# Block one's attention: transposes and value products one piece later, and a last head that takes its queries and keys first

### Which function is being tuned?

```python
def dilated_attention_mixer(x, w_qkv, w_o, rel_bias):
    qkv = (x @ w_qkv).reshape(B, S, N_GROUPS, 3, HEADS_PER_GROUP, HEAD_DIM)
    for g in range(N_GROUPS):      # windows (128, 512, 2048), dilations (1, 4, 16)
        o, lse = dilated_group_attention(q, k, v, ...)   # banded softmax with bias
    alpha = jax.nn.softmax(jnp.stack(lses), axis=0)      # across the groups
    o = jnp.sum(alpha[..., None] * jnp.stack(outs), axis=0)
    return o.reshape(B, S, ATTN_OUT_WIDTH) @ w_o
```

### Which lines change?

In every head but the last, the logits' transposes of tiles 0, 1, 2 move from after pieces 5, 6, 7 to after pieces 6, 7, 8, and that of tile 3 goes after piece 0 of the next head. The value products follow one piece behind. The value matrices are transposed after pieces 2, 4 and 5. The far groups' value products come before the near ones and get a signal of their own, so that ACT can copy bank 6 out before the near ones are done. VectorE waits, tile by tile, for the previous head's transpose where it waited once for all four.

The last head takes its six query and key pieces first (the host orders the weights so), and its value pieces last. Its own logits of tiles 0, 1, 2 stand after pieces 6, 7, 8. Its transposes alternate between banks 5 and 4. The output projection's first step needs only heads up to a - 2 to be stored. The warming matmuls on bank 3 in this stage become 3 and 12 where there were 6.

```diff
-KINDS = [("v", 0), ("v", 1), ("v", 2), ("q", 0), ("k", 0), ("q", 1), ("k", 1), ("q", 2), ("k", 2)]
+VALUES_FIRST = [("v", 0), ("v", 1), ("v", 2), ("q", 0), ("k", 0), ("q", 1), ("k", 1), ("q", 2), ("k", 2)]
+VALUES_LAST = VALUES_FIRST[3:] + VALUES_FIRST[:3]
...
+def turn_bank(a, i):
+    return 4 if a == HEADS - 1 and i % 2 else 5
+
+
+def pe_turn_one(pe, c, a, i, free):
     pe.wait_ge(*c.s.normalized[a, i])
-    if t0_free:
-        pe.wait_ge(*t0_free)
+    if free:
+        pe.wait_ge(*free)
+    b = c.bank[turn_bank(a, i)]
     for j in range(1 if i == 0 else 0, 4):
-        m = pe.matmul(c.bank[5][:, j * P:j * P + P], c.logit[i][:, j * P:j * P + P], c.ident[:, :], is_transpose=True)
+        m = pe.matmul(b[:, j * P:j * P + P], c.logit[i][:, j * P:j * P + P], c.ident[:, :], is_transpose=True)
     c.s.turned.on(m, (a, i))
...
     if i == 0 and a:
         pe.wait_ge(*c.s.groups_added[a - 1])
     w, v = slice(i * P, i * P + P), c.v[s]
+    for g in (1, 2):
+        m = pe.matmul(c.bank[6][:, w], v[g][:, i, :], pt[:, (g + 1) * P:(g + 2) * P], start=g == 1, stop=g == 2, skip_group_check=True)
+    c.s.far_weighted.on(m, (a, i))
     near = range(1 if i == 0 else 0, 2)
     for j in near:
-        pe.matmul(c.bank[7][:, w], v[0][:, i - 1 + j, :], pt[:, j * P:j * P + P], start=j == near[0], stop=j == 1, skip_group_check=True)
-    for g in (1, 2):
-        m = pe.matmul(c.bank[6][:, w], v[g][:, i, :], pt[:, (g + 1) * P:(g + 2) * P], start=g == 1, stop=g == 2, skip_group_check=True)
+        m = pe.matmul(c.bank[7][:, w], v[0][:, i - 1 + j, :], pt[:, j * P:j * P + P], start=j == near[0], stop=j == 1, skip_group_check=True)
     c.s.weighted.on(m, (a, i))
+
+
+def pe_rows_one(pe, c, h, g, free):
+    pe.wait_ge(*c.s.evicted["qkv", 9 * h + kinds(h).index(("v", g))])
+    if free:
+        pe.wait_ge(*free)
+    for i in range(TT):
+        m = pe.matmul(c.bank[5][:, i * P:i * P + P], c.vt[g][:, i, :], c.ident[:, :], is_transpose=True)
+    c.s.rows_turned.on(m, ("attn", h, g))
 
 
 LOGIT_BANKS = (3, 4)
 LOGITS_AT = {0: 0, 1: 1, 2: 2, 3: 3}
-TURN_AT = {5: 0, 6: 1, 7: 2, 8: 3}
-VALUES_AT = {6: 0, 7: 1, 8: 2}
+TURN_AT = {6: 0, 7: 1, 8: 2}
+VALUES_AT = {7: 0, 8: 1}
+ROWS_AT = {2: 0, 4: 1, 5: 2}
+OWN_LOGITS_AT = {6: 0, 7: 1, 8: 2}
+OWN_ROWS_AT = {7: 0, 8: 1}
+
+
+def rows_at(h):
+    return OWN_ROWS_AT if h == HEADS - 1 else ROWS_AT
 
 
 def pe_attention_one(pe, c, z):
-    t0_free = None
+    free, last = None, HEADS - 1
     for h in range(HEADS):
         a = h - 1
         for j in range(9):
@@ -763,42 +790,47 @@
                 pe.wait_ge(*c.s.evicted["qkv", n - 3])
                 pe_project(pe, c, ("qkv", n), c.bank[j % 3][:, :], z.hi, z.lo)
             if h >= 2 and j == 0:
-                pe_values_one(pe, c, a - 1, 3)
+                pe_turn_one(pe, c, a - 1, 3, free)
+                free = c.s.turned_out["act", a - 1, 3]
+            if h and j in TURN_AT:
+                pe_turn_one(pe, c, a, TURN_AT[j], free)
+                free = c.s.turned_out["act", a, TURN_AT[j]]
             if h and j in LOGITS_AT:
                 pe_logits_one(pe, c, a, LOGITS_AT[j])
+            if h == last and j in OWN_LOGITS_AT:
+                pe_logits_one(pe, c, h, OWN_LOGITS_AT[j])
+            if h >= 2 and j in (0, 1):
+                pe_values_one(pe, c, a - 1, 2 + j)
             if h and j in VALUES_AT:
                 pe_values_one(pe, c, a, VALUES_AT[j])
-            if j in (2, 4, 6):
-                g = j // 2 - 1
-                pe.wait_ge(*c.s.evicted["qkv", 9 * h + g])
-                if t0_free:
-                    pe.wait_ge(*t0_free)
-                for i in range(TT):
-                    m = pe.matmul(c.bank[5][:, i * P:i * P + P], c.vt[g][:, i, :], c.ident[:, :], is_transpose=True)
-                c.s.rows_turned.on(m, ("attn", h, g))
-                t0_free = c.s.rows_out["attn", h, g]
-            if h and j in TURN_AT:
-                pe_turn_one(pe, c, a, TURN_AT[j], t0_free)
-                t0_free = c.s.turned_out["act", a, TURN_AT[j]]
-    a = HEADS - 1
-    pe_logits_one(pe, c, a, 0)
-    pe_logits_one(pe, c, a, 1)
+            if j in rows_at(h):
+                pe_rows_one(pe, c, h, rows_at(h)[j], free)
+                free = c.s.rows_out["attn", h, rows_at(h)[j]]
+    a = last
+    pieces = pe_together(pe, c, [("attn_out", n) for n in range(3)], [c.bank[j][:, :] for j in range(3)], c.oh, c.ol,
+                         lambda k: c.s.hi_done["attn_o", a - 2] if k == 0 else c.s.hi_done["attn_o", k] if k >= a - 1 else None,
+                         lambda k: c.s.stored["attn", a - 2] if k == 0 else c.s.stored["attn", k] if k >= a - 1 else None)
+    pe.wait_ge(*c.s.evicted["qkv", 9 * a + 8])
+    next(pieces)
+    pe_turn_one(pe, c, a - 1, 3, free)
+    pe_logits_one(pe, c, a, 3)
+    pe_values_one(pe, c, a - 1, 2)
+    pe_rows_one(pe, c, a, 2, c.s.turned_out["act", a - 1, 3])
+    next(pieces)
     pe_values_one(pe, c, a - 1, 3)
-    pieces = pe_together(pe, c, [("attn_out", n) for n in range(3)], [c.bank[j][:, :] for j in range(3)], c.oh, c.ol,
-                         lambda k: c.s.hi_done["attn_o", a - 1] if k == 0 else c.s.hi_done["attn_o", a] if k == DC - 1 else None,
-                         lambda k: c.s.stored["attn", a - 1] if k == 0 else c.s.stored["attn", a] if k == DC - 1 else None)
-    pe_logits_one(pe, c, a, 2)
-    next(pieces)
-    pe_logits_one(pe, c, a, 3)
     for _ in range(4):
         next(pieces)
-    for i in range(DIL):
-        pe_turn_one(pe, c, a, i, t0_free)
-        t0_free = c.s.turned_out["act", a, i]
-        if i < 2:
-            next(pieces)
-        pe_values_one(pe, c, a, i)
-    pe_warm(pe, c, 3, 6)
+    pe_turn_one(pe, c, a, 0, c.s.rows_out["attn", a, 2])
+    pe_turn_one(pe, c, a, 1, c.s.biased[a, 3])
+    next(pieces)
+    pe_values_one(pe, c, a, 0)
+    pe_turn_one(pe, c, a, 2, c.s.turned_out["act", a, 0])
+    pe_values_one(pe, c, a, 1)
+    pe_turn_one(pe, c, a, 3, c.s.turned_out["act", a, 1])
+    pe_values_one(pe, c, a, 2)
+    pe_warm(pe, c, 3, 3)
+    pe_values_one(pe, c, a, 3)
+    pe_warm(pe, c, 3, 12)
     for _ in pieces:
         pass
     pe_warm(pe, c, 3, 8)
...
+            if h >= 2 and j == 0:
+                act_turned_out_one(act, c, a - 1, 3)
+            if h and j in TURN_AT:
+                act_turned_out_one(act, c, a, TURN_AT[j])
             if h and j in LOGITS_AT:
                 act_exp_one(act, c, a, LOGITS_AT[j])
-            if h >= 2 and j == 0:
+            if h >= 2 and j == 1:
                 act_far_out(act, c, a - 1)
-            if h >= 2 and j == 1:
+            if h >= 2 and j == 2:
                 act_finish_one(act, c, a - 1)
             if h and j == 3:
                 act_move_near(act, c, a)
             if h and j == 4:
                 act_joint(act, c, a)
-            if j in (2, 4, 6):
-                g = j // 2 - 1
-                act.wait_ge(*c.s.rows_turned["attn", h, g])
-                c.s.rows_out.on(act.activation(c.v[h % 2][g][:, :, :].rearrange("p a b -> p (a b)"), c.bank[5][:, :], ACT.Copy), ("attn", h, g))
-            if h and j in TURN_AT:
-                act_turned_out_one(act, c, a, TURN_AT[j])
-    a = HEADS - 1
-    act_exp_one(act, c, a, 0)
-    act_far_out(act, c, a - 1)
-    act_exp_one(act, c, a, 1)
-    act_finish_one(act, c, a - 1)
-    act_exp_one(act, c, a, 2)
+            if j in rows_at(h):
+                act_rows_one(act, c, h, rows_at(h)[j])
+            if h == last and j in OWN_LOGITS_AT:
+                act_exp_one(act, c, h, OWN_LOGITS_AT[j])
+    a = last
+    act_turned_out_one(act, c, a - 1, 3)
+    act_rows_one(act, c, a, 2)
     act_exp_one(act, c, a, 3)
     act_move_near(act, c, a)
     act_joint(act, c, a)
+    act_far_out(act, c, a - 1)
+    act_finish_one(act, c, a - 1)
     for i in range(DIL):
         act_turned_out_one(act, c, a, i)
     act_far_out(act, c, a)
...
     dve.wait_ge(*c.s.logits_ready[a, i])
     if i == 0:
         dve.wait_ge(*c.s.bias_loaded[s][a])
-        if a:
-            dve.wait_ge(*c.s.turned[a - 1, DIL - 1])
+    if a:
+        dve.wait_ge(*c.s.turned[a - 1, i])
     d = c.s.biased.on(dve.tensor_tensor(w[:, every], b[:, every], c.bias[s][:, every], ALU.add), (a, i))
...
-            if h >= 2 and j == 0:
+            if h >= 2 and j == 1:
                 dve_add_groups(dve, c, a - 1)
-            if h >= 2 and j == 1:
+            if h >= 2 and j == 2:
                 dve_finish_one(dve, c, a - 1)
             if h and j == 4:
                 dve_joint(dve, c, a)
@@ -998,20 +1038,20 @@
                 dve_normalize_one(dve, c, a, 0)
             if h and j in (5, 6, 7):
                 dve_normalize_one(dve, c, a, j - 4)
+            if h == HEADS - 1 and j in OWN_LOGITS_AT:
+                dve_softmax_one(dve, c, h, OWN_LOGITS_AT[j])
     a = HEADS - 1
-    dve_softmax_one(dve, c, a, 0)
-    dve_softmax_one(dve, c, a, 1)
-    dve_add_groups(dve, c, a - 1)
-    dve_softmax_one(dve, c, a, 2)
```

(52 more changed lines are left out.)

### What did one profiled run look like?

One profiled execution on the slowest core, in us unless ns is written; L12 is line 12 of the kernel. 1 busy time (PEld: TensorE's weight loads), 2 busy tenths in 40 slices (PEclk: granted clock), 3 DMA queues, 4 the chain that ended last, 5 costly groups with the idle time before them and its releaser, 6 DMA issues.

```text
span 3010.0 us, 41557 instructions
## 1 busy us (share of the span) xinstructions
PE 2944.5 (98%) x15198; PEld 2476.8 (82%) x15206; DVE 1525.8 (51%) x3197; ACT 839.6 (28%) x1963; POOL 1942.9 (65%) x2192
## 2 busy tenths in 40 slices
PE   9999998999999999999999999999999999999999
PEld 7887887888888878888888888888888888888887
DVE  3444345377730684777224646663235564674332
ACT  1221122332210452222112226552102213664110
POOL 6555553699987788999776762225778584123775
PEclk9999999999999999999999999999999999999999
DMA  4222221132222222222323221111233231111222
GB/s 145 81 81 81 84 81 57 59 103 98 94 96 97 78 77 85 98 96 95 112 90 133 91 91 43 36 36 64 98 112 127 85 112 64 36 43 36 92 98 91
DMA packets 70217, 254.12 MB, mean 84 GB/s; under 512 B 8320, under 2 KB 8832, under 8 KB 69248
## 3 DMA queue, kind: packets, MB, share of 16 engines
q1 hardware_dynamic: 65696, 232.81, 23.6%
q10 hardware_dynamic: 4320, 18.65, 1.7%
HBM read 244.09 MB, written 2.10 MB: 82 GB/s over the span
## 4 chain that ended last, share of the span: by engine, by line
PE 85%; DVE 6%; POOL 5%; ACT 2%; issue 2%; DMA 0%; DVEq 0%; ACTq 0%; SPq 0%; POOLq 0%
PE bank L413 22%; PE bank L415 22%; PE bank L414 22%; PE bank L2087 3%; POOL w_lo L2440 3%; PE bank L2072 2%; POOL w_hi L2436 1%; PE bank L1787 1%; PE bank L453 1%; PE bank L440 1%; PE bank L445 1%; PE bank L441 1%; ACT near_stat_by_residue L828 1%; PE bank L2053 1%; PE bank L1493 1%
## 5 line engine op out<-in xcount | busy, mean ns | idle before, releaser
L2440 POOL TENSOR_TENSOR w_lo<-w_raw,w_hi 128x256 fp32r<-128x256 f32 x1728 | 1410.2, 847 | 36.0
L2436 POOL TENSOR_SCALAR w_hi<-w_raw 128x1024 fp32r<-128x1024 f32 x432 | 490.2, 1135 | 1000.3 <-PE bank L415 898.2
L413 PE MATMUL bank<-in_hi,w_hi 128*128 128x512 f32 x1408 | 555.7, 395 | 0.7 <-POOL w_lo L2440 0.7
L415 PE MATMUL bank<-in_hi,w_lo 128*128 128x512 f32 x1408 | 549.1, 390 | 0.0
L414 PE MATMUL bank<-in_lo,w_hi 128*128 128x512 f32 x1408 | 548.6, 390 | 0.0
L413 PE MATMUL bank<-z_hi,w_hi 128*128 128x512 f32 x976 | 392.8, 402 | 0.4 <-POOL w_lo L2440 0.4
L415 PE MATMUL bank<-z_hi,w_lo 128*128 128x512 f32 x976 | 381.4, 391 | 0.0
L414 PE MATMUL bank<-z_lo,w_hi 128*128 128x512 f32 x976 | 381.0, 390 | 0.0
L415 PEld LDWEIGHTS bank<-in_hi,w_lo 128*128 128x128 f32 x1408 | 264.5, 188 | 56.6
L413 PEld LDWEIGHTS bank<-in_hi,w_hi 128*128 128x128 f32 x1408 | 264.8, 188 | 53.7 <-issue 1.1
L414 PEld LDWEIGHTS bank<-in_lo,w_hi 128*128 128x128 f32 x1408 | 264.9, 188 | 52.9
(11 more groups left out here) (461 smaller groups left out, 5194.7 us busy)
## 6 DMA issues: line engine op xcount, KB each, us to landing
w_raw<-in_units SPq DMA_DIRECT2D x434, 512.0 KB, 3.4
o_all<-in_cmp_w ACTq DMA_DIRECT2D x4, 2048.0 KB, 8.2
x_res<-in_x ACTq DMA_DIRECT2D x4, 512.0 KB, 7.8
bias<-in_bias ACTq DMA_DIRECT2D x8, 256.0 KB, 2.7
mem_in<-in_mem ACTq DMA_DIRECT2D x2, 1024.0 KB, 8.1
nsa_q_hi<-nsa_q_hi SPq DMA_DIRECT2D x16, 128.0 KB, 2.3
nsa_q_lo<-nsa_q_lo SPq DMA_DIRECT2D x16, 128.0 KB, 2.3
out<-x_res ACTq DMA_DIRECT2D x4, 512.0 KB, 2.6
```

The source lines that it names most:

```text
L413: pe.matmul(out, hi[:, w], rh, start=start and n == 0, stop=False)
L415: last = pe.matmul(out, lo[:, w], rh, start=False, stop=stop and n == len(tiles) - 1)
L2436: d = c.s.unit_hi.on(pool.tensor_scalar(c.w_hi[s][:, :], c.w_raw[s][:, :], 1.0, 0.0, ALU.mult, ALU.add))
L2440: last = pool.tensor_tensor(c.w_lo[s][:, w], c.w_raw[s][:, w], c.w_hi[s][:, w].bitcast(F32), ALU.subtract)
```

### How fast was the old version?

| | before |
|---|---|
| median of 3 runs | 3006.75 us |
| the profiled execution's own time | 3011.5 us |
| its span | 3010.0 us |
| PE busy (share of span) | 2944.5 us (98%) |
| DVE busy | 1525.8 us (51%) |
| ACT busy | 839.6 us (28%) |
| POOL busy | 1942.9 us (65%) |
| granted TensorE clock, mean | 0.994 |

### What was predicted before the run?

TensorE, running its queue in order, was taken to set the stage's time through waits between pieces. Loop 22 us plus end 6 us gave 3006.75 - 28 = 2979 us, 2969 to 2992 in eight of ten cases.

### Did it help?

Faster: a run takes 1.0% less time than it did.

| | before | after |
|---|---|---|
| median | 3003.4 us (4 runs) | 2975.69 us (4 runs) |
| ratio of the two | | 0.9899, 95% interval 0.9868 to 0.993 |
| the profiled execution's own time | 3011.5 us | 2972.79 us |
| its span | 3010.0 us | 2971.2 us |
| PE busy | 2944.5 us (98%) | 2932.2 us (99%) |

The kernel is faster by about 1%; 1.01% of 3003.4 us is 30 us, between 21 and 40 us by the interval. One of the four runs after took 14472.46 us; the ratio leaves it out, and the median, which counts it, is the mean of 2972.79 and 2978.6 us.

The account below looks back on a forecast made before the run.

Parts of the forecast that it names:

- The loop, forecast at 22 us: Seven heads inside the loop: 18.0 us of waits, 2 us of refill and some 2 us of slow clock go, 22 us in sum.
- 18.0 us of waits: TensorE's waits in seven loop heads vanish: 12.5 us for the normalised tile, 5.5 us for ScalarE's copy of value rows.
- 2 of refill behind fourteen waits: Loop: refilling TensorE's pipeline after fourteen waits costs an estimated 0.2 us each, of which 2 us are counted.
- 2 of one half-clock stretch: Behind the longest wait, matmuls come 0.43 us apart instead of 0.23 at half clock, costing some 2 us once.
- some 4 us to spare: Loop: with transposes one piece later, the normalised tile has already been there for some 4 us.
- The end, forecast at 6 us: End of the stage: 42.6 us shrinks to about 35 us, output projection steps covering the 13.1 us chain; saves 6 us more.
- logits that move into the loop: End of the stage: 1.4 us of its logits reappear in the loop.
- the wait for the last head's high part: End of the stage: this wait, within the 4.6 us for high parts, stays.
- The strongest way to the other side: Work crossing heads makes VectorE and ScalarE hold TensorE up, 4 us a head, clock falls: about 3031 us; slower given 0.02.
- all of the stage's gain reach the end: Whole kernel: no other engine is near its limit here, so all 28 us reach the end.

### Why the prediction held, and which term was mis-sized

**The cause.** TensorE sets the time of this stage and runs its queue in order. Before the change it came, in seven heads of the loop, to the first transpose of the logits 1.60 us (once 2.90 us) before VectorE had normalised the tile, and one piece later to a second user of PSUM bank 5 0.78 us before ScalarE had copied the first one's rows out. One piece later both are ready. With only heads 0 to 5 put back to the old places the stage grew by 17.05 us, with exactly the old waits (9.6 and 4.7 us). With the order of before and only the chain that makes the tile shortened by some 2.4 us (16 small copies made one), the stage shrank by 19.46 us. The two runs hold each other up: asking later and delivering earlier both buy the time back.

**The loop, forecast at 22 us.** The forecast counted 18.0 us of waits, 2 of refill behind fourteen waits and 2 of one half-clock stretch. Measured: the 18.0 us are gone; a head is 2.87 us shorter with 2.38 of waits, so refill is 0.49 a head, 3.4 over seven; the half-clock stretch, 2.9 of 3 us at the lower level, cost about 1.45. Together 22.9 us, and the loop ended 23.27 us earlier; the rest is work that moved out of it (next paragraph). Each term was right in kind; refill was too small (14 waits at the 0.2 us of the forecast make 2.8, of which it counted 2) and the clock too large. The forecast also gave the normalised tile some 4 us to spare. That holds for the first head measured (4.2 us), but head 6 has only 1.7 us.

```profile
476.20:479.20 3.00, 2.97 (x9) 2.49 (x10) 2.14 (x6) 0.49 (x1) 1.25 (x2) 0.52 0.18 61
```

(That is the kernel before, busy time by stretch; the number behind ACT and POOL, 0.52, is the granted clock.)

**The end, forecast at 6 us: the term that was mis-sized.** The forecast walked the new end at 35 us and it took 34.61. But it took the old one as 42.6 us, where from the end of the last piece to the next piece it was 44.19, and it took 1.4 us off the gain for logits that move into the loop. Those are the logits of tiles 0 and 1, some 1.6 us. In return one more tile's transposes and one more tile's value product of head 6 now stand behind the last piece, and so do the transposes of two of the last head's value matrices, some 2.1 us together. So nothing should have come off: the loop lost half a microsecond of work and the end took it on. The end gave 9.58 us. Most of it is idle time, 8.9 us before and 0.6 after, and two half-clock stretches that cost about 3.4 us; nine added warming matmuls (18 in the trace) take 2 us back. The forecast had also let the wait for the last head's high part stay. It no longer shows as idle time, since warming matmuls fill it; without them it was 2.46 us.

**What the end is worth alone.** With the loop shifted but the last head and the end as before, the stage was only 5.16 us longer, since the old end then ran without a half-clock stretch and with 1.6 us less of waits (7.3 where there were 8.9). So of the 32.85 us, 17.05 are the shift of six heads and 5.16 the new last head and end, each measured by putting it alone back. The rest, 10.6 us, came back in neither run: head 6's own waits and refill (3.68 + 0.49), three half-clock stretches (about 4.9) and the 1.6 us of waits that the old end loses with the shift. That sums to 10.7, against 10.6, but this last split is read from the traces, not from a run of its own.

**Parts of the change.** Moving the third value matrix's transpose from after piece 6 to after piece 5 is worth 4.76 us of the 17.05 (put back alone). The second bank at the end is worth 0.85 us. The warming matmuls ahead of the last step are worth less than nothing: without them the stage was 0.67 us shorter (the last two figures are from one trace each).

**The strongest way to the other side** was that work crossing into the next head makes VectorE and ScalarE hold TensorE up there. The trace after the change shows no wait of TensorE between 30 and 470 us.

**The sum.** 22 + 6 = 28 us were forecast. The stage gave 32.85 us, the whole kernel 30 us by its ratio (21 to 40). 2979 us were forecast and 2975.69 measured, within the range. That it came so near is in part luck. The forecast fell 4.9 us short for the stage and started from 3006.75 us, where the median with a fourth run is 3003.4. And it let all of the stage's gain reach the end, where less of it arrived: against 3001.1 us for the kernel before (nine runs), the kernel with heads 0 to 5 put back took 10.7 us less, with the old end 20.9, with the third value matrix put back 25.2 and with the shorter chain 15.1, while their stages were 15.8, 27.7, 28.1 and 19.5 us shorter. The missing 3 to 7 us lie in code that is the same in all; what takes them there is not shown.

The Trainium skill, "Perfetto Trace Analysis", section "Optimization Strategy", says to find the gaps on the engine that matters, see which semaphore it waits for, and make those dependencies start sooner or complete faster. This case's runs agree: completing faster alone was worth 19.46 us. The change left the chain as it was and let the engine reach the wait later, with useful work in front. That also took the waits for the copied value rows, 5.5 us before, of which the faster chain left 5.4.

### What carries over to other kernels?

In an engine that runs in order, place an instruction by when its operand is ready in the steady state, with a margin. Here reaching the first transpose one slot later (at 108.86 us, where TensorE had stood ready at 103.03) cost nothing and hid waits of 1.6 to 2.9 us, and each wait also had a refill of 0.14 to 0.24 us behind it. Look at the head with the least margin: one of seven was left with 1.7 us. Two users of one PSUM bank in one slot made the second one wait for the copy in every head, in either order (0.67 to 0.78 us); a slot apart they did not.

To measure such a change, choose the first instruction behind it as a marker in the trace. With six heads put back the marker agreed with the sum by rows to 0.2 us (17.05 and 17.2), where whole executions of one kernel spread over 10 us.

Count what moves out of a stretch as well as what moves in. And look behind warming matmuls for waits: the list of waits doesn't show what they cover.

### What did the runs show of the hardware?

A wait cost TensorE more than its length: 0.24 us of refill when the transposes waited (61.73 - 58.86 - 2.38 = 0.49 us for two waits; 61.73 - 59.89 - 1.60 = 0.24 us for one, where only the chain was shortened), and 0.14 us when the value rows waited (59.67 - 58.86 - 0.67).

The granted clock fell behind some waits and not behind others of the same length. It was at half speed (1.2 of 2.4 GHz; 512-column matmuls 0.43 us apart in place of 0.23) at once behind waits of 2.90 and 3.05 us in the kernel before and of 3.09 us in the one with the shorter chain, and from 1.3 us behind one of 2.85 us in the kernel before. It stayed full behind waits of 2.87 us (the old end on the shifted loop) and 2.46 us (no warming matmuls). Each of the three stretches before cost 1.4 to 1.7 us. Two of the stretches before, busy time by stretch:

```profile
506.00:510.00 4.00, 3.72 (x9) 2.94 (x10) 1.67 (x5) 1.32 (x5) 0.00 (x0) 0.57 0.00 0
...
522.00:527.00 5.00, 4.88 (x20) 4.21 (x21) 1.64 (x7) 0.49 (x1) 0.00 (x0) 0.66 0.00 0
```

So the clock's part of such a gain can't be read off the length of a wait alone: of two waits of 2.85 and 2.87 us one had a half-clock stretch behind it and the other had none. What decided it is not shown. The Trainium skill, "TensorE: Matmul & The Clock Gate", section "What's actually happening", says that the clock has two levels, 1.2 and 2.4 GHz, and falls when the engine was idle. The spacings of 0.43 and 0.23 us and the falls behind waits agree with that.
